# Turning 32 x 32 systems and their inverses with TensorE and VectorE instead of through DRAM, with the conditioning sums of a chain step in one place

## The edit

The round trips through DRAM are replaced. TensorE multiplies the 32 x 32 blocks of `lt` by the identity, in 32 x 32 tiles of its array with 256 moving columns (16 products), into four PSUM banks so that each head's blocks stand on that head's 32 partitions. One VectorE transpose of 32 x 32 blocks then brings them onto the lanes. The inverses go back by a VectorE transpose, 16 more such products, and one copy on ScalarE, which the rest tiles wait for. 8 rest tiles instead of 12 come ahead of the chain, one of them at a time with the turning of keys and the first merges, and 12 are in its steps 0 to 6. Of the 24 conditioning sums 4 stand ahead of the chain, and a step has 3 (the last 2), all of them behind `merge_t(n + 1, 0)`; the finishing of `ya` stands ahead of the last ones instead of among them. The exponentials and products for `kg` come earlier, in the place of `dec`, and all four products on GpSimd. The third value conv goes behind the first `merge_p`. The order of buffers in the ring follows.

```diff
-REST_SLOTS = 6
-REST_BEFORE = 12
-REST_SLOT = [i % REST_SLOTS for i in range(REST_BEFORE)] + [0, 1, 2, 3, 4, 0, 1, 2]
-ADA_MAIN = [4, 4, 3, 3, 4, 3, 3]
+REST_SLOTS = 5
+REST_BEFORE = 8
+REST_SLOT = [i % REST_SLOTS for i in range(len(REST))]
+REST_FIRST = [[8], [11], [13], [], [], [], []]
+REST_SECOND = [[9, 10], [12], [14, 15], [], [], [], []]
+REST_HALVES = [None, None, None, 16, 17, 18, 19]
+ADA_BEFORE = 4
+ADA_FIRST_GAP = [0] * 7
+ADA_SECOND_GAP = [3, 3, 3, 3, 3, 3, 2]
...
-        kg = sb("kg", 67, [NH, TT, P])
+        kg = dec
...
+        turned_lanes = sb("turned_lanes", 135, [NB, TT, SUB])
...
@@ sync engine: what is gone @@
-            def systems_out(i):
-                sp.wait_ge(s.lt_ready, i + 1)
-                sp.dma_start(kk_dram[KO[i], :, 0:P * P].rearrange("n (r c) -> r n c", c=P),
-                             lt[:, KO[i], :, :]).then_inc(s.system_out[i], 16)
-
-            def systems_in(i):
-                sp.wait_ge(s.system_out[i], s.system_base + 16)
-                blocks = kk_dram[KO[i]].rearrange("n (b e) -> (n b) e", e=SUB * P + SUB)
-                sp.dma_start(lower_lanes[KO[i] * SUB:(KO[i] + 1) * SUB, 0, :, :],
-                             blocks[:, 0:SUB * P].rearrange("l (r c) -> l r c", c=P)[:, :, 0:SUB]).then_inc(s.kk_in, 16)
-
-            sp.wait_ge(s.v_mm, 1)
-            systems_out(0)
-            for i in range(1, NH):
-                systems_out(i)
-                systems_in(i - 1)
-            systems_in(NH - 1)
...
-            sp.wait_ge(s.inverse_step, N_LANE)
-            for hd in range(NH):
-                sp.dma_start(inv_dram[:, hd].rearrange("n b r c -> n b (r c)"),
-                             inv_lanes[hd * SUB:(hd + 1) * SUB, 0].rearrange("p r c -> p (r c)")).then_inc(s.inv_out, 16)
-            sp.wait_ge(s.inv_out, 16 * NH)
-            rows = inv_dram.rearrange("n h b c i -> (b c) n h i")
-            sp.dma_start(inv_rows[:, 0:1, :, :], rows[:, 0:1, :, :]).then_inc(s.inv_first_in, 16)
-            sp.dma_start(inv_rows[:, 1:TT, :, :], rows[:, 1:TT, :, :]).then_inc(s.inv_in, 16)
...
@@ GpSimd: kg of all four heads, ahead of the q conv @@
+            pool.wait_ge(s.k_norm, NH)
+            for hd in range(NH):
+                pool.wait_ge(s.egb, 2 + hd + 1)
+                pool.tensor_tensor(kg[:, hd, :, :].rearrange("p t n -> p (t n)"),
+                                   kg[:, hd, :, :].rearrange("p t n -> p (t n)"), k_t[:, hd, :],
+                                   ALU.mult).then_inc(s.kg_ready, 1)
...
@@ ScalarE @@
+            act.wait_ge(s.gate_bc_in, 16)
+            act.wait_ge(s.ba_mm, 2)
+            act.activation(egb_ext[:, :, 0:2], dec[:, :, TT - 2, P - 2:P], ACT.Exp).then_inc(s.egb, 1)
+            act.activation(egb_ext[:, :, 2:OUT], dec[:, :, TT - 1, :], ACT.Exp).then_inc(s.egb, 1)
+            act.wait_ge(s.egb, 2)
+            for hd in range(NH):
+                act.activation(kg[:, hd, :, :], dec[:, hd, :, :], ACT.Exp).then_inc(s.egb, 1)
...
+            act.wait_ge(s.rows_moved, 2)
+            act.activation(inv_rows[:, :, :, :].rearrange("p h t n -> p h (t n)"),
+                           ps[:, 0:2, :].rearrange("p k (g n) -> p g k n", g=2), ACT.Copy).then_inc(s.inverse_rows, 1)
...
-            act.wait_ge(s.consts, 2)
-            for i in range(REST_BEFORE):
-                rest_take(i)
-                if KT_LAG <= i < KT_LAG + TT - 1:
-                    key_turned(i - KT_LAG)
-                if i == 0:
-
-                    act.wait_ge(s.gate_bc_in, 16)
-                    act.activation(egb_ext[:, :, 0:2], dec[:, :, TT - 2, P - 2:P], ACT.Exp).then_inc(s.egb, 1)
-                    act.activation(egb_ext[:, :, 2:OUT], dec[:, :, TT - 1, :], ACT.Exp).then_inc(s.egb, 1)
-                if i < NH:
-                    act.activation(kg[:, i, :, :], dec[:, i, :, :], ACT.Exp).then_inc(s.egb, 1)
-                if i == NH:
-                    act.preload_act_table_set(SILU)
-                if NH < i < 2 * NH:
-                    v_silu(i - NH)
-                if i == 2 * NH:
-                    spread(0)
...
-            turned(0)
+            act.wait_ge(s.consts, 2)
+            spread(0)
             spread(1)
+            for i in range(REST_BEFORE):
+                rest_take(i)
+                if i >= 1:
+                    key_turned(i - 1)
+                if i == 1:
+                    turned(0)
+                if i in V_SILU_AT:
+                    v_silu(1 + V_SILU_AT.index(i))
...
@@ VectorE @@
-            dve.wait_ge(s.kk_in, 16 * NH)
-            dve.wait_ge(s.lane_zero, 2)
+                       1.0).then_inc(s.lanes, 1)
+            dve.wait_ge(s.lanes_moved, 1)
+            dve.transpose(lower_lanes[:, 0, :, :].rearrange("p r c -> p c r"),
+                          ps[:, 4:8, 0:TT * SUB].rearrange("p b (n c) -> p c n b", c=SUB)).then_inc(s.lanes, 1)
+            dve.wait_ge(s.lanes, LANES_IN)
...
+            dve.wait_ge(s.inverse_step, N_LANE)
+            dve.wait_ge(s.v_mm, 2)
+            dve.transpose(turned_lanes[:, :, :, :].rearrange("p b n i -> p i n b"),
+                          inv_lanes[:, 0, :, :].rearrange("p a i -> p i a")).then_inc(s.inverse_step, 1)
             v_conv(1)
             v_conv(2)
-            v_conv(3)
...
             merge_p(0, 0)
+            v_conv(3)
             merge_t(0, 0)
+            for i in range(ADA_BEFORE):
+                ada_sum(ADA_DVE + i)
+            late = ADA_DVE + ADA_BEFORE
             for n in range(TT):
                 merge_p(n, 1)
                 merge_t(n, 1)
+                if n + 1 < TT:
+                    for i in range(ADA_FIRST_GAP[n]):
+                        ada_sum(late + i)
+                    late += ADA_FIRST_GAP[n]
...
-                for i in range(ADA_MAIN[n]):
-                    if n == 6 and i == 1:
-                        dve.wait_ge(s.ya_rstd, 1)
-                        for j in range(AT):
-                            ins = dve.scalar_tensor_tensor(out=y_cat[:, j, :], in0=ya_c[:, j, :],
-                                                           scalar=col[:, C_NA + j:C_NA + j + 1], in1=sq_own[:, j, :],
-                                                           op0=ALU.mult, op1=ALU.mult)
-                        ins.then_inc(s.ya_ready, 1)
-                    ada_sum(ADA_DVE + sum(ADA_MAIN[:n]) + i)
                 if n == 2:
                     dve.wait_ge(s.q_rstd, 1)
                     dve.tensor_tensor(flat(q_c[:, :, :]), flat(q_c[:, :, :]), flat(sq_own[:, :, :]),
                                       ALU.mult).then_inc(s.q_norm, 1)
+                if n == 6:
+                    dve.wait_ge(s.ya_rstd, 1)
+                    for j in range(AT):
+                        ins = dve.scalar_tensor_tensor(out=y_cat[:, j, :], in0=ya_c[:, j, :],
+                                                       scalar=col[:, C_NA + j:C_NA + j + 1], in1=sq_own[:, j, :],
+                                                       op0=ALU.mult, op1=ALU.mult)
+                    ins.then_inc(s.ya_ready, 1)
+                for i in range(ADA_SECOND_GAP[n]):
+                    ada_sum(late + i)
+                late += ADA_SECOND_GAP[n]
...
@@ TensorE @@
+            value_half(1, 0, 0, KT // 2)
+
+            def quarter(n):
+                return slice(n * SUB, (n + 1) * SUB)
+
+            pe.wait_ge(s.lt_ready, NH)
+            for b in range(NB):
+                for hd in range(NH):
+                    mm = pe.matmul(ps[quarter(hd), 4 + b, 0:TT * SUB], ident[quarter(b), quarter(b)],
+                                   lt[quarter(b), hd, :, quarter(b)], start=True, stop=True)
+            mm.then_inc(s.lanes_moved, 1)
+            value_half(1, 0, KT // 2, KT)
             value_half(1, 1)
             for j in (2, 3):
                 value_half(j, 0)
                 value_half(j, 1)
 
+            pe.wait_ge(s.v_conv, 3)
+            pe.wait_ge(s.inverse_step, N_LANE + 1)
+            for pair in range(2):
+                if pair:
+                    pe.wait_ge(s.rows_moved, 1)
+                for hd in (2 * pair, 2 * pair + 1):
+                    for b in range(NB):
+                        mm = pe.matmul(ps[quarter(b), hd % 2, pair * TT * SUB:(pair + 1) * TT * SUB],
+                                       ident[quarter(hd), quarter(hd)],
+                                       turned_lanes[quarter(hd), b, :, :].rearrange("p t n -> p (t n)"),
+                                       start=True, stop=True)
+                mm.then_inc(s.rows_moved, 1)
+
             def rest_tile(i):
 
                 if i == 0:
-                    pe.wait_ge(s.v_conv, 3)
+                    pe.wait_ge(s.inverse_rows, 1)
                     pe.wait_ge(s.h_masked, 1)
+                elif i == 1:
+                    pe.wait_ge(s.v_conv, 6)
...
-            turned_system(0)
-            chain_rest(0, 0)
-            merge_p(0, 0)
-            chain_rest(0, 1)
-            merge_t(0, 0)
```

(98 more changed lines are left out.)

29 lines of the change are left out of this document (2 added, 27 removed).

## The program it belongs to

```python
mod = silu(c) @ ada_w + ada_b                 # the conditioning sums: six vectors of 1024
q, k, v = split(silu(causal_dwconv(qkv, conv_qkv_w)))      # 4 heads of 128
g = -exp(a_log) * softplus(alpha + dt_bias);  beta = sigmoid(beta_logit)
lower = where(strict, (k * beta) @ k.T * decay, 0)         # one system per chunk and head
sol = triangular_solve(lower, [v * beta, k * beta * exp(g)], unit_diagonal=True)
intra = where(causal, q @ k.T * decay, 0)
for i in chunks:                                           # the chain
    v_new = u_i - w_i @ state
    o_i = q_i @ state + intra_i @ v_new
    state = state * chunk_decay_i + k_dec_i.T @ v_new
x = x + gt1 * (concat(ya, rmsnorm(o) * silu(z)) @ w_out)
x = x + gt2 * ((silu(gate) * up) @ w_down)                 # behind an own rmsnorm and a conv
```

## Where the time went without the edit

| | |
|---|---|
| time, median of 3 | 434.17 us (430.64 to 445.55) |
| span of the profiled execution, slowest core | 417.9 us (412.0 to 417.9 over the cores) |
| PE busy | 379.5 us, 91% |
| DVE busy | 281.7 us, 67% |
| ACT busy | 187.5 us, 45% |
| POOL busy | 49.7 us, 12% |
| mean granted TensorE clock, by core | 0.960 to 0.973 |
| rest tiles (L1515), 20 tiles | 41.2 us busy on PE |
| conditioning sums in the chain (L1001, ada_late), 24 | 28.0 us busy on DVE |
| inverse DMAs: inv_dram<-inv_lanes, inv_rows<-inv_dram | 4 issues of 128 KB; 64 KB and 448 KB |

### One profiled run, no edit

How to read it: one execution, slowest core, us unless ns; L and a number is a source line. 1 busy time by engine, 2 the same in 40 slices (tenths; PEclk the granted TensorE clock), 3 DMA queues, 4 the chain that set the end, 5 groups by cost and what they waited for, 6 DMA issues and landing times.

```text
span 417.9 us, 6672 instructions; the slowest of 8 cores (412.0 to 417.9 us)
## 1 busy us (share of the span) xinstructions
PE 379.5 (91%) x2570; PEld 327.2 (78%) x2570; DVE 281.7 (67%) x597; ACT 187.5 (45%) x361; POOL 49.7 (12%) x63
## 2 busy tenths in 40 slices
PE   8659999995999999949889899899999998999992
PEld 7227777673988899938778888799899997898991
DVE  0389994889786999014766776632768766785565
ACT  2674454869601169532232322323445433443544
POOL 5200000323300009730005000000000000000000
PEclk9699999999899999997999999999999999999997
DMA  7977990060189149861998343589999999999401
GB/s 230 318 249 238 266 316 11 0 202 2 33 206 248 69 107 268 278 218 42 297 318 288 152 152 149 196 268 314 347 336 331 305 350 343 341 297 344 161 1 50
DMA packets 37025, 90.28 MB, mean 216 GB/s; under 512 B 11233, under 2 KB 16513, under 8 KB 36866
## 3 DMA queue, kind: packets, MB, share of 16 engines
q1 hardware_dynamic: 34978, 82.52, 61.2%
q10 hardware_dynamic: 2016, 7.34, 5.9%
HBM read 86.69 MB, written 3.16 MB: 215 GB/s over the span
## 4 chain that ended last, share of the span: by engine, by line
PE 51%; DVE 21%; DMA 21%; ACT 4%; issue 2%; SPq 1%; ACTq 0%; POOL 0%; DVEq 0%; POOLq 0%
PE ps L1729 12%; DMA ada_gate<-ada_in 8%; DVE ada_late L1001 7%; DMA inv_rows<-inv_dram 6%; PE ps L1621 3%; PE ps L1411 3%; PE ps L1412 3%; PE ps L1420 3%; DVE sub_tmp L1174 3%; DVE inv_lanes L1178 3%; DMA kk_dram<-lt 3%; PE ps L1662 2%; DMA dec<-grid_dram 2%; PE ps L1385 2%; DVE lt L1135 2%; PE ps L1391 2%
## 5 line engine op out<-in xcount | busy, mean ns | idle before, releaser
L1729 PEld LDWEIGHTS ps<-h,ring 128*128 128x128 f32 x704 | 82.3, 190 | 4.2 <-issue 1.6
L1729 PE MATMUL ps<-h,ring 128*128 128x130 f32 x704 | 83.6, 275 | 0.9 <-DVE h L1294 0.9
L1515 PE MATMUL ps<-h_ext,rest_raw 128*128 128x130 f32 (+2 forms) x320 | 41.2, 279 | 0.0
L1515 PEld LDWEIGHTS ps<-h_ext,rest_raw 128*128 128x128 f32 x320 | 38.0, 190 | 0.7 <-ACT ac L836 0.2
L1313 DVE TENSOR_TENSOR down_lo<-ring,down_hi 128x1024 fp32r<-128x1024 f32 x22 | 26.9, 1223 | 8.2 <-ACT down_hi L965 8.2
L1001 DVE SCALAR_TENSOR_TENSOR ada_late<-ada_late,c_act 128x1024 f32<-128x1024 f32 x24 | 28.0, 1211 | 0.0
L1391 PE MATMUL ps<-h_hi,wv_hi 128*128 128x512 f32 x64 | 25.9, 405 | 0.0
L1395 PE MATMUL ps<-h_hi,wv_lo 128*128 128x512 f32 x64 | 24.9, 390 | 0.0
L1392 PE MATMUL ps<-h_lo,wv_hi 128*128 128x512 f32 x64 | 24.9, 389 | 0.0
L965 ACT ACTIVATE down_hi<-ring 128x1024 fp32r<-128x1024 f32 x22 | 22.9, 1042 | 0.0
L1391 PE MATMUL ps<-down_hi,act_hi 128*128 128x512 f32 x44 | 19.1, 434 | 3.2 <-ACT act_hi L976 3.2
(11 more groups left out here) (275 smaller groups left out, 814.6 us busy)
## 6 DMA issues: line engine op xcount, KB each, us to landing
ring<-wbig_in SPq DMA_DIRECT2D x74, 512.0 KB, 13.1
ada_late<-ada_in SPq DMA_DIRECT2D x24, 512.0 KB, 6.6
ada_early<-ada_in SPq DMA_DIRECT2D x16, 512.0 KB, 5.8
rest_raw<-wrest_in ACTq DMA_DIRECT2D x14, 512.0 KB, 7.5
x_t<-x_in SPq DMA_DIRECT2D x8, 512.0 KB, 8.9
ada_gate<-ada_in SPq DMA_DIRECT2D x8, 512.0 KB, 11.0
rest_raw<-wrest_in SPq DMA_DIRECT2D x6, 512.0 KB, 9.3
wv_raw<-wv_in SPq DMA_DIRECT2D x4, 512.0 KB, 9.5
```

Of the source, the lines that this page charges most:

```text
L1515: mm = pe.matmul(bank(rest_bank(i))[:, lo:EXT], rest_raw[REST_SLOT[i]][:, k, :], h_ext[:, k, lo:EXT], start=(k == 0), stop=(k == KT - 1))
L1729: mm = pe.matmul(dst[:, 0:OUT], w[:, k, :], h2[:, k, :], start=(k == 0), stop=(k == KT - 1))
```

## Measured

The edit cost 3.6% of the run time.

The changed kernel took 448.81 us, median of 4 (446.04 to 450.69), against 439.69 us (430.64 to 445.55) for the kernel before. The ratio is 1.036 with a 95% interval of 1.022 to 1.049, so it is slower, and the forecast of 429 us (421 to 438) missed on the wrong side.

The account below looks back on a forecast made before the run. TensorE, busy almost all the time between values and output projection, was taken as the bound: 14 us gained, less 6.5 for small products, 1.5 for the copy and 1 for new waits, leaves 5, so 429 us (421 to 438 in 8 of 10 cases).

Parts of the forecast that it names:

- the end of the inverses' DMA: Ahead of the chain: TensorE waits 3.6 us and 2.6 us, and a low clock costs about 3.4 us, all to be regained.
- the mask behind the conditioning sums: In the chain: TensorE waits 5.4 us in five steps behind four sums; three sums should give back about 4.5 us.
- The forecast's way to the slower side: Small tiles don't overlap, 13.7 us in all, and TensorE idles before the rest tiles, its clock low again: 439 us.
- The 32 small products that turn the blocks: Added on TensorE: 32 products, two records each, overlapping across column groups, 80 to 125 ns a record, 5 to 8 us.
- the warm-up's products in a quarter of the columns: Warm-up on TensorE: 63 ns a record rotating over column groups, 120 in one group, for 128 columns; taken to show overlap.
- The waits before the chain: TensorE ahead of the chain: 3.6 us for the first spread, then 2.6 us for the first residual, counted as gain.
- their copy on ScalarE: Ahead of the rest tiles: the added copy on ScalarE was to cost 1.5 us.
- The low clock before the chain: At the end of the inverses' DMA: TensorE's granted clock of 0.72 over 12 us, costing about 3.4 us, to be regained.

## Looking back

### Why the prediction was wrong: every term was priced at a clock of 1.00

**The main cause.** The changed kernel is slower because TensorE runs at a granted clock of 0.81 for a large part of the span, on all 8 cores in each of its first nine executions and on 20 of 32 on a third chip, and not because its order of work is longer. The forecast was 429 us, 5 less than the 434.17 us of the kernel before. That it is the clock and not the order is shown three ways.
- With the products of both kernels multiplying zeros and the order of work kept, no core had such a stretch, and the changed kernel took 417.14 us against 419.35, faster by 2.2 us; on real data, on another occasion, it took 448.81 against 439.69.
- On real data and one chip, the cores of the changed kernel that were not low had a mean span of 412.1 us (12 cores), and those of the kernel before of 412.8 us (54 cores).
- Within one execution on real data, of the changed kernel with its first loads of rest weights held back, cores at 1.00 ended after 410 to 416 us and cores with one low stretch after 432 to 434. One stretch costs a core some 20 us, more than all waits that the change could remove.

**Where TensorE is the bottleneck, its waits are what there is to gain: right, for a clock that stays.** The forecast said that the end of the inverses' DMA and the mask behind the conditioning sums hold TensorE up, and that the change gives this back. At a clock of 1.00, with zeros, the waits for the mask (`pm`) fell from 5.4 us in the trace before to 1.5, that for the first spread of the inverses (`um`, on ScalarE) from 3.6 us to nothing, and that for the first residual (`rr`, the start of the chain) from 2.6 to 0.9. One reading was loose: only three of the five waits for the mask, 2.8 us in all, stood behind four sums; the other two, of 1.1 and 1.5 us, stood behind three.

**The step that failed: everything was priced at a granted clock of 1.00.** The trace before showed 1.00 in all dense stretches of all cores, and I took that as given. It was one execution of a kernel that in 11 later ones, on one chip, had a low stretch on 54 of 88 cores. The changed kernel had one on 40 of 40 cores there, and on 20 of 32 against 2 of 56 on a third chip. The forecast's way to the slower side spoke of a low clock too, but only of one after an idle gap, as in the 12 us at 0.72 of the trace before. That one came as well, 6 us at 0.57, and cost 2.6 us; the one that made the kernel slower is of the other kind, at 0.81 in the midst of unbroken work.

**The numbers before held a sign of it.** The profiled execution had a span of 417.9 us, and the measured times were 430.64 to 445.55. In all later runs the measured time lies only 1.7 to 2.0 us above the span of the slowest core. So the trace came from an execution of about 420 us (an estimate from these two numbers), quicker than any of the measured ones, which by this had low stretches in them already. The forecast took its 5 us, worked out for a core at 1.00, from the 434.17 us of cores that were not.

**What begins the low stretches: in part open.** The one at 112 us is tied to the first loads of rest weights, which the change moved from 125 to 108 us, beside the values. In three traces of the unaltered changed kernel it begins at 112 to 116 us on 16 of 24 cores, and in four with those loads held to 125 us on none of 32 (in one of the four the exponentials were late too). Three of the four stand beside a trace of the unaltered kernel from the same chip. The loads alone don't explain it: in the kernel before, which has other transfers at that time, 2 of 16 cores fell at 112 us. On two cores of the changed kernel a stretch began at 40 us, where both kernels do the same work. The low stretch from about 195 us comes in the chain's first step, with 3 rest tiles in it and no wait longer than 0.9 us just before it. Giving TensorE a wait of 8.4 us there lowered the share of low cores from 20 of 48 to 4 of 32 and made two of four executions 7 to 9 us faster than any with the loads late and no such wait. That is a lean and no proof: those numbers are small, the pause shifts other work too, and whether the fuller first steps do it as well was not tried.

**Moving the loads back mends little of the time.** On the third chip the kernel took 435.7 us with the loads late and 435.75 unaltered, since a stretch from 195 us costs a core at least as much as one from 112. On the first of the three chips of the later runs it took 439.31 us with loads and exponentials late against 448.63 unaltered; by the mean clocks, two stretches in one execution had become rarer.

**The sum at a clock of 1.00 was off in four terms.** It said 5 us to gain; the slowest core gained 2.2 us and the mean over cores only 0.9 (413.4 to 412.5 us).
- The 32 small products that turn the blocks were put at 5 to 8 us; their 64 records took 2.35 us at the low clock, some 37 ns each where 80 to 125 were put. So tiles of 32 x 32 overlap more than the warm-up's products in a quarter of the columns, from which the forecast took 63 ns a record of half as many columns.
- The waits before the chain, 3.6 and 2.6 us, were read from the slowest core. In the same trace the first was 0 to 2.7 us on the others, and in the kernel before with zeros one core waited 1.1 us in all at that place. So a part of what the DMA cost was spread between cores (407 to 419 us), which the change narrowed (410 to 416).
- A new wait was not priced: 1.9 us of TensorE for the transposed inverses on VectorE, beside 1.2 us for their copy on ScalarE (put at 1.5). And 0.9 us of the wait for the first residual stayed.
- The low clock before the chain was put at 3.4 us, from the mean over 12 us. In the same trace it was at half from 187 to 194 us, and TensorE worked in only about 5 of them, which is some 2.5 us lost. Behind the two new waits the granted clock is 0.57 for 6 us of unbroken work, some 2.6 us lost, which gives all of it back.

### What to carry to other kernels

Where TensorE is busy for 90% of an 8-core kernel, a wait taken away is not yet time gained: look at the granted clock of every core in several executions before counting it, and treat a profile with 1.00 everywhere as one draw. Hold its span against the measured times: here it lay 13 us below the quickest of them, where about 2 us is usual, and that was the sign that the trace and the times were of different clocks. To tell a longer order of work from a lower clock, run both kernels once with operands of zero, the order of work kept; here a loss of 3.6% on real data became a gain of 0.5%. Or compare, on real data, only cores that are not low (412.1 against 412.8 us here). And read a wait in several cores: the slowest core's wait for the first spread, 3.6 us, was the largest and not the typical one.

### What the runs showed of the hardware

- A granted clock of 0.81 in the midst of unbroken work, for pairs of cores together. In the traces it begins at about 40 (two cores of the changed kernel), 112, 155, 195, 280 to 305 or 315 us, and where it begins early enough it ends under unchanged load: from 112 to about 272 us on one core, from about 200 to 356 on another, and in the kernel before from about 155 to 316 on one core and from 112 to 272 on another. A kernel can hold two of them (112 to 272 and 316 to the end).
- It depends on the data: on one chip none of 80 cores of the changed kernel with zeros, against 24 of 32 on real data with its first loads held back. It differs from chip to chip: the same kernel before took 418 to 421 us on two chips and 431 on another.
- At 0.81 a group of 32 records of 130 columns in the MLP takes 4.27 us instead of 3.58, a factor of 1.19; a low stretch of some 155 us costs the changed kernel about 20 us, and the kernel before, in which part of it falls on TensorE's waits, about 13.
- 16 products in 32 x 32 tiles of the array, with 256 columns each, took 0.74 us at a granted clock of 0.81.
